# A hybrid attention and recurrence layer: activation stores on GpSimd's DMA queue, weight casts inside the first mixer chunk, the second recurrence recorded ahead of the second attention

## The diff under test

- The stores of q, xl and gl in A and of the output in D are issued by GpSimd instead of SyncE; q gets four staging buffers instead of two.
- Stream W is gone. In chunk D0 each weight tile is loaded from float32 DRAM by a casting DMA on GpSimd, used, and stored from the buffer to bfloat16 DRAM, also by GpSimd; chunks D1 to D7 load that copy through SyncE.
- In A the rope load of each later tile waits for the fourth square of the tile before it; at the start the `w_in` loads wait for squares of x from the second load on (before: from the third).
- C1 is recorded before B1 and no longer waits for attention outputs of B1. The doubled buffers lie in the memory of C alone and are used from D1 on (`LATE = 1`).
- The scheduler's model and its priorities change: 0.4 us instead of 0.06 us for an issue on SyncE, one modelled DMA channel for each of the two issuing engines, and B0 ahead of C0, and both ahead of A1, on TensorE. `gate` stays 0.

```diff
-        a_left = [sum(o["stream"][0] == "A" for o in ops)]
+        a_left = {k: sum(o["stream"] == k for o in ops) for k in ("A0", "A1")}
...
-                if a_left[0] > self.gate:
+                if a_left["A0"] > 0 or a_left["A1"] > self.gate:
...
-                cand = [6, 7]
+                cand = [6, 7] if a_left["A1"] == 0 else [6, 7, 2, 3]
...
-                ch = 1 if o["stream"] == "W" else 0
-                f = max(s + cost + 2.0, dma_free[ch]) + o["nbytes"] / (100e3 if ch else 180e3)
+                ch = 1 if o["eng"] == "pool" else 0
+                f = max(s + cost + 2.0, dma_free[ch]) + o["nbytes"] / 180e3
...
-        qst = [RA.alloc([128, 512], BF16) for _ in range(2)]
+        qst = [RA.alloc([128, 512], BF16) for _ in range(4)]
...
-                     after=[] if n < 2 else [sqid[2 * min(3, n - 2)]])
+                     after=[] if n < 1 else [sqid[2 * min(3, n - 1)]])
...
-                     writes=[("rope", tc % 2)], dma="rope%d" % (tc % 2), cost=0.06, nbytes=1 << 19)
+                     writes=[("rope", tc % 2)], dma="rope%d" % (tc % 2), cost=0.4, nbytes=1 << 19,
+                     after=[sqid[3]] if sqid else [])
...
-                        P.op("sp", lambda e: e.dma_start(out=q_d[sq][fc, tc], in_=qst[o]),
-                             reads=[("qst", o)], writes=[("qd", sq, fc, tc)], dma="qst%d" % o, cost=0.06, nbytes=131072)
+                        P.op("pool", lambda e: e.dma_start(out=q_d[sq][fc, tc], in_=qst[o]),
+                             reads=[("qst", o)], writes=[("qd", sq, fc, tc)], dma="qst%d" % o, cost=0.6, nbytes=131072)
...
-                    P.op("sp", lambda e: e.dma_start(out=dst, in_=stg[b]), reads=[("stg", b)], writes=[key],
-                         dma="stg%d" % b, cost=0.06, nbytes=262144)
+                    P.op("pool", lambda e: e.dma_start(out=dst, in_=stg[b]), reads=[("stg", b)], writes=[key],
+                         dma="stg%d" % b, cost=0.6, nbytes=262144)
...
-        def rec_W():
-            P.stream = "W"
-            jobs = []
-            for h in range(2):
-                jobs.append((wo_s[h * 512:(h + 1) * 512], w_out[h * 512:(h + 1) * 512], [("wos", o) for o in range(h * 4, h * 4 + 4)], 512 * 1024))
-            for f in range(0, NFC, 2):
-                sl = slice(f * 128, (f + 2) * 128)
-                jobs.append((wg_s[sl], w_gate[sl], [("wgs", f), ("wgs", f + 1)], 256 * 1024))
-                jobs.append((wu_s[sl], w_up[sl], [("wus", f), ("wus", f + 1)], 256 * 1024))
-            for o in range(8):
-                sl = slice(o * 128, (o + 1) * 128)
-                jobs.append((wd_s[sl], w_down[sl], [("wds", o)], 128 * DFF))
-            spots = ticks[0][16:] + ticks[1]
-            for n, (dst, src, keys, ne) in enumerate(jobs):
-                g = n % 4
-                P.op("pool", lambda e, dst=dst, src=src: e.dma_start(out=dst, in_=src),
-                     writes=keys + [("wcast", g)], dma="wcast%d" % g, cost=1.0, nbytes=ne * 4,
-                     after=[spots[n * len(spots) // len(jobs)]])
...
-        RL = Region(arena, RB_.start, AD0)
+        RL = Region(arena, RCC.start, AD0)
...
-        BC_KEYS = ([("Pb", i) for i in range(3)] + [("qb", i) for i in range(2)] + [("osb", i) for i in range(2)]
-                   + [("smb", i) for i in range(2)] + ["xlp", "zg", "lro"]
-                   + [(n, i) for n in ("xc", "xcb") for i in range(2)]
-                   + [(n, u) for n in ("ua", "ut", "us") for u in UNITS])
+        C_KEYS = (["xlp", "zg", "lro"] + [(n, i) for n in ("xc", "xcb") for i in range(2)]
+                  + [(n, u) for n in ("ua", "ut", "us") for u in UNITS])
         dc = {"g": 0, "d": 0, "o": 0, "t": 0, "s": 0, "r": 0, "ng": 6, "nd": 2, "nt": 2}
-        LATE = 3
-
-        def w_slot(src, key, n):
+        LATE = 1
+
+        def w_load(g, buf, key, group, src, dst, dkey, n):
+
+            rows = slice(n * 128, (n + 1) * 128)
+            flat = buf.rearrange("p a b -> p (a b)")
+            nb = buf.shape[1] * 32768
+            if g == 0:
+                P.op("pool", lambda e: e.dma_start(out=flat, in_=src[rows]),
+                     writes=[key], dma=group + "c", cost=0.6, nbytes=nb * 2)
+                P.op("pool", lambda e: e.dma_start(out=dst[rows], in_=flat),
+                     reads=[key], writes=[(dkey, n)], dma=group + "s", cost=0.6, nbytes=nb)
+            else:
+                P.op("sp", lambda e: e.dma_start(out=flat, in_=dst[rows]),
+                     reads=[(dkey, n)], writes=[key], dma=group, cost=0.4, nbytes=nb)
+
+        def w_slot(g, src, dst, dkey, n):
             sl = dc["g"] % dc["ng"]
             dc["g"] += 1
-            P.op("sp", lambda e: e.dma_start(out=wr[sl].rearrange("p a b -> p (a b)"), in_=src[n * 128:(n + 1) * 128]),
-                 reads=[(key, n)], writes=[("wr", sl)], dma="wr%d" % sl, cost=0.06, nbytes=262144)
+            w_load(g, wr[sl], ("wr", sl), "wr%d" % sl, src, dst, dkey, n)
             return sl
...
-                wl = w_slot(wo_s, "wos", oc)
+                wl = w_slot(g, w_out, wo_s, "wos", oc)
...
-                for T, wsrc, wk in ((G, wg_s, "wgs"), (U, wu_s, "wus")):
-                    sl = w_slot(wsrc, wk, fc)
+                for T, wsrc, wdst, wk in ((G, w_gate, wg_s, "wgs"), (U, w_up, wu_s, "wus")):
+                    sl = w_slot(g, wsrc, wdst, wk, fc)
...
-                P.op("sp", lambda e, oc=oc, sl=sl: e.dma_start(out=wdb[sl].rearrange("p a b -> p (a b)"),
-                                                               in_=wd_s[oc * 128:(oc + 1) * 128]),
-                     reads=[("wds", oc)], writes=[("wdb", sl)], dma="wd%d" % sl, cost=0.06, nbytes=720896)
+                w_load(g, wdb[sl], ("wdb", sl), "wd%d" % sl, w_down, wd_s, "wds", oc)
...
-                P.op("sp", lambda e, i=i, oc=oc: e.dma_start(out=outT3[:, oc, g0:g0 + 512], in_=ot[i]),
-                     reads=[("ot", i)], dma="ot%d" % i, cost=0.06, nbytes=262144)
+                P.op("pool", lambda e, i=i, oc=oc: e.dma_start(out=outT3[:, oc, g0:g0 + 512], in_=ot[i]),
+                     reads=[("ot", i)], dma="ot%d" % i, cost=0.6, nbytes=262144)
...
-        P.op("pool", lambda e: e.dma_start(out=Wg, in_=w_rgi), writes=["Wg"], dma="c_wg", cost=1.0, nbytes=1 << 20)
+        P.op("pool", lambda e: e.dma_start(out=Wg, in_=w_rgi), writes=["Wg"], dma="c_wg", cost=1.0, nbytes=1 << 20,
+             after=[ticks[0][4]])
         rec_C(0, ((), (), (), ()))
         rec_B(0)
         rec_A(1)
-        rec_W()
+        rec_C(1, ((), (), (), ()))
         rec_B(1)
-        rec_C(1, [[fin[1][n]] for n in (0, 4, 8, 12)])
         P.handoff(D_EARLY, A_KEYS)
-        P.handoff(D_LATE, BC_KEYS)
+        P.handoff(D_LATE, C_KEYS)
...
-            return {"K": 0, "A0": 0.5, "A1": 1, "C0": 2, "B0": 3, "C1": 3.2, "B1": 3.5}.get(s, 4)
+            return {"K": 0, "A0": 0.5, "B0": 1, "A1": 2, "C0": 1.5, "C1": 3.2, "B1": 3.5}.get(s, 4)
```

More of the change, by code:

```diff
@@ L148, in banks_for @@
             elif t.kind == "S1":
-                cand = [2]
+                cand = [2] if a_left["A1"] == 0 else [0]
             elif t.kind == "O":
@@ L254, in order @@
             if o["stream"][0] == "A":
-                a_left[0] -= 1
-                if a_left[0] == self.gate:
+                a_left[o["stream"]] -= 1
+                if held and a_left["A0"] == 0 and a_left["A1"] <= self.gate:
                     for j in held:
                         ready[j] = max(ready[j], s)
-                        arrive(j)
+                        b_seen[0] = True
+                        avail[ops[j]["eng"]].append(j)
+                    held.clear()
             for j in succ[i]:
@@ L488, in build @@
         P.stream = "K"
-        P.op("sp", lambda e: e.dma_start(out=PR, in_=prm), writes=["PR"], dma="c_prm", cost=0.06, nbytes=36000)
+        P.op("sp", lambda e: e.dma_start(out=PR, in_=prm), writes=["PR"], dma="c_prm", cost=0.4, nbytes=36000)
         P.op("pool", lambda e: e.dma_start(out=cm_bf, in_=cmat), writes=["cm"], dma="c_cm", cost=1.0, nbytes=262144)
@@ L525, in build @@
                   + [("xsq", b) for b in range(4)]
-                  + [(n, b) for n in ("sqb", "rsb", "qnb", "qst") for b in range(2)]
-                  + [("stg", b) for b in range(4)])
+                  + [(n, b) for n in ("sqb", "rsb", "qnb") for b in range(2)]
+                  + [(n, b) for n in ("stg", "qst") for b in range(4)])
         def load_w_in(sqid):
@@ L546, in load_x @@
                                                           in_=xT3[:, 2 * i:2 * i + 2, g0:g0 + 512]),
-                         writes=[("xin", i)], dma="xin%d" % i, cost=0.06, nbytes=1 << 19)
+                         writes=[("xin", i)], dma="xin%d" % i, cost=0.4, nbytes=1 << 19)
                 P.op("sp", lambda e: e.dma_start(out=ropet[tc % 2], in_=rope[:, :, tc * 512:tc * 512 + 512]),
-                     writes=[("rope", tc % 2)], dma="rope%d" % (tc % 2), cost=0.06, nbytes=1 << 19)
```

(28 more changed lines are left out.)

## The computation

```python
u = rms_norm(h, norm_mix)                                 # x: (16, 2048, 1024) float32
q, k, v, xl, gl = split(u @ w_in)                         # 512 | 128 | 128 | 512 | 512
q, k = rope(rms_norm(q, q_norm)), rope(rms_norm(k, k_norm))
attn_out = softmax(q k^T / 8) v                           # 8 query heads, 2 kv heads, head 64, no mask
xc = conv4(xl)                                            # centred depthwise convolution
for direction in (forward, backward):                     # gated linear recurrence, by scan
    r, i = sigmoid(xc @ w_r + b_r), sigmoid(xc @ w_i + b_i)
    a = exp(-8 r softplus(-lam)); y += scan(a, sqrt(1 - a*a) * i * xc)
lru_out = y * gelu(gl)
h = h + concat(rms_norm(attn_out), rms_norm(lru_out)) @ w_out
u = rms_norm(h, norm_ffn)                                 # SwiGLU channel mixer, d_ff = 2816
h = h + (silu(u @ w_gate) * (u @ w_up)) @ w_down
```

## Baseline

| what | value |
|---|---|
| time, median of 3 runs | 2148.61 us (2141.56 to 2152.28) |
| the profiled execution | 2146.48 us, span 2144.9 us |
| TensorE (PE) busy | 1841.4 us, 86% |
| ScalarE (ACT) busy | 1075.1 us, 50% |
| VectorE (DVE) busy | 906.6 us, 42% |
| GpSimd (POOL) busy | 187.9 us, 9% |

### One profiled run, no edit

The page is one execution under the profiler, slowest core; times in us unless marked ns, Lnnn a source line. Parts: engine busy times, 40 slices in busy tenths (PEclk is TensorE's granted clock), DMA queues, the critical chain, the costliest instruction groups (busy, mean ns, idle before and its releaser), DMA issues.

```text
span 2144.9 us, 24585 instructions; the slowest of 8 cores (2107.9 to 2144.9 us)
## 1 busy us (share of the span) xinstructions
PE 1841.4 (86%) x8113; PEld 729.9 (34%) x8272; DVE 906.6 (42%) x1159; ACT 1075.1 (50%) x1345; POOL 187.9 (9%) x132
## 2 busy tenths in 40 slices
PE   5846668646899998889888887899999999999999
PEld 2422234111233332223222332343444444444444
DVE  3537955454331214443544531534343433534342
ACT  3737756867887889888989510212120211212110
POOL 1003400242000001112111100000000000000000
PEclk9977889767999999999999999899999999999999
DMA  9685867666232222333421577347657475474642
GB/s 193 186 154 142 170 165 149 168 122 145 76 97 79 78 73 71 102 105 109 133 76 54 156 200 217 117 133 228 192 176 253 139 213 189 133 236 138 188 150 94
DMA packets 146919, 310.98 MB, mean 145 GB/s; under 512 B 18096, under 2 KB 30512, under 8 KB 146128
## 3 DMA queue, kind: packets, MB, share of 16 engines
q1 hardware_dynamic: 143312, 285.72, 44.2%
q0 software_dynamic: 3488, 23.69, 7.8%
HBM read 282.44 MB, written 69.99 MB: 164 GB/s over the span
## 4 chain that ended last, share of the span: by engine, by line
PE 66%; DMA 14%; ACT 8%; issue 5%; DVE 4%; SPq 1%; POOL 1%; POOLq 0%; DVEq 0%; ACTq 0%
PE ps_all L477 51%; PE ps_all L771 9%; PE ps_all L734 6%; DMA xl_d<-arena 4%; DMA arena<-xT 3%; ACT arena L739 2%; DMA arena<-rs_d 2%; DVE arena L806 2%; ACT arena L819 1%; DMA arena<-xl_d 1%; DMA arena<-wd_s 1%; DVE arena L842 1%; DMA arena<-gl_d 1%; ACT arena L832 1%; POOL arena L801 1%
## 5 line engine op out<-in xcount | busy, mean ns | idle before, releaser
L477 PE MATMUL ps_all<-arena 128*128 128x512 bf16 (+1 forms) x6065 | 1432.2, 380 | 212.3 <-ACT arena L819 25.5
L477 PEld LDWEIGHTS ps_all<-arena 128*128 128x128 bf16 x6224 | 608.3, 100 | 935.8 <-issue 328.8
L739 ACT ACTIVATE arena<-ps_all 128x1024 bf16<-128x1024 f32 x512 | 517.3, 1032 | 91.6 <-PE ps_all L771 73.2
L771 PE MATMUL ps_all<-arena 128*65 128x512 bf16 x1024 | 397.6, 411 | 9.0 <-DVE arena L747 5.6
L981 ACT ACTIVATE arena<-ps_all 128x512 f32<-128x512 f32 x176 | 104.9, 597 | 569.0 <-PE ps_all L477 551.2
L734 PE MATMUL ps_all<-arena 64*128 64x512 bf16 x1024 | 209.5, 404 | 78.1 <-ACT arena L739 69.8
L983 DVE SCALAR_TENSOR_TENSOR arena<-arena,ps_all 128x512 f32<-128x512 f32 x176 | 120.5, 686 | 288.6 <-ACT arena L981 287.0
L986 DVE SCALAR_TENSOR_TENSOR arena<-arena,ps_all 128x512 bf16<-128x512 f32 x176 | 120.8, 687 | 131.0 <-PE ps_all L477 126.2
L771 PEld LDWEIGHTS ps_all<-arena 128*65 128x65 bf16 x1024 | 106.2, 113 | 175.2 <-issue 133.5
L734 PEld LDWEIGHTS ps_all<-arena 64*128 64x128 bf16 x1024 | 52.7, 93 | 299.5 <-issue 299.5
L960 ACT ACTIVATE arena<-arena 128x512 bf16<-128x512 f32 x64 | 39.9, 637 | 150.5 <-DVE arena L954 120.1
(11 more groups left out here) (50 smaller groups left out, 746.4 us busy)
## 6 DMA issues: line engine op xcount, KB each, us to landing
arena<-wd_s SPq DMA_DIRECT2D x64, 704.0 KB, 5.9
arena<-wg_s SPq DMA_DIRECT2D x176, 256.0 KB, 3.1
arena<-wu_s SPq DMA_DIRECT2D x176, 256.0 KB, 3.1
arena<-xT SPq DMA_DIRECT2D x64, 512.0 KB, 8.1
arena<-wo_s SPq DMA_DIRECT2D x64, 256.0 KB, 3.1
outT<-arena SPq DMA_DIRECT2D x64, 256.0 KB, 5.6
xl_d<-arena SPq DMA_DIRECT2D x32, 256.0 KB, 7.6
gl_d<-arena SPq DMA_DIRECT2D x32, 256.0 KB, 3.6
```

The costliest lines, as they stand in the source:

```text
L477: P.op("pe", lambda e: e.matmul(t.ap(n) if ap is None else ap(t), lhsT=lhsT, rhs=rhs, start=start, stop=stop), reads=reads, writes=[t], co ...
L739: P.op("act", lambda e: e.activation(out=pb, in_=T.ap(1024), func=AF.Exp, scale=0.125), reads=[T], writes=[("Pb", si % 3)], cost=c_act(102 ...
L771: P.op("pe", lambda e, u=u, V=V: e.matmul(O.ap(1024)[0:65, u * 512:(u + 1) * 512], lhsT=V[:, stl, :], rhs=pb[:, u * 512:(u + 1) * 512], st ...
```

## Forecast, written ahead of the run

TensorE was taken to bound the kernel behind about 600 us, landing transfers the first 500 us, where gain must come. 2148 - 75 - 15 + 25 = 2073, rounded up to 2080 us for replacement waits, range 2025 to 2150 us.

## Timing with the edit

The kernel now needs 3.8% less time.

The change makes the kernel faster. The ratio to the kernel before is 0.962, 95% interval 0.9582 to 0.9657; the runs compared took 2061.66, 2065.62 and 2066.93 us, against 2141.56 to 2152.28 us before. Three further runs of the kernel after (2316.53 to 2350.15 us), in which the cores of one or both dies had a lower granted clock, are left out of the comparison. The profiled execution took 2065.62 us, span 2064.1 us, the slowest core being core 7.

A forecast was written before the change was run, and what follows sets the result against it.

The forecast's parts named there:

- The step that said the casts make the front wait for landing stores and loads: First 560 us: landings compete with the weight casts; removing two thirds of stores' 90 us, a fifth of loads' 76, saves 75.
- The step that credited part of those 75 us to taking the stores off SyncE's list: Front, first 500 us: stores off SyncE's list, together with the casts gone, were to save 75 us; no separate share given.
- The charge of 25 us for casting inside the first chunk: First chunk: some 140 of 168 us of casting-queue time return, plus stores; attention fills part of the gaps, costing 25 us.
- The rival case: First chunk starved by GpSimd's in-order list: 95 us more tail, about 2170 us; chance of slower by over 0.5%: 0.20.
- The 15 us for the early recurrence and the doubled buffers: Second recurrence moved early into a stretch with TensorE half busy, plus doubled buffers: together a gain of 15 us.

## Afterwards

### Why the prediction was right, and which terms were off

The time of 2065 us lies 15 us from the forecast of 2080 us, and within its range. The main cause is the move of the weight casts out of the projections. Made alone in the kernel before, it took the time from 2143.06 to 2084.53 us, ratio 0.9728 (all ratios are to the kernel before), and attention then started at 331.1 us instead of 389.5 us. Put back alone into the kernel after, the casts raised its ratio from 0.962 to 0.9967.

- The step that said the casts make the front wait for landing stores and loads was right. In the first 560 us of the chain of waits those landings held 90 us (xl stores) and 76 us (loads of x and xl), and I forecast 75 us less. With the casts alone moved, the xl stores and xl loads left the chain, the loads of x grew from 47 to 61 us, and other work took up part of the room: the net was 58 us. The store of an xl tile then landed in 2.9 us instead of 8.6 us, and VectorE waited 10.7 instead of 61.2 us for stores of q.
- The step that credited part of those 75 us to taking the stores off SyncE's list was wrong. With them back on SyncE the kernel after took 2061.72 us, ratio 0.9631, and with the casts alone moved the stores stayed on SyncE and still landed early. SyncE's list was not what held them; the landing was. The Trainium skill's page "DMA: Bandwidth & Descriptors", section "Issuing engines are not separate DMA queues", says that transfers issued by sync, scalar or gpsimd run on the same 16 DMA engines and that spreading them only saves issue time; this pair of runs agrees, 0.9631 against 0.962.
- The charge of 25 us for casting inside the first chunk holds in the order of work that the new scheduling gives and not in the old one. Moving the casts alone in the kernel before cost nothing there: the first mixer activation and the first output addition lie 272.6 us apart (555.3 to 827.9 us), against 272.5 us (622.7 to 895.2 us) in the kernel before, and attention and tail (the time behind attention) together take 1754 against 1755 us. The DMA engines were busy only 0.29 of the time between 600 and 1200 us of the kernel before, so the casts had room; that this is why they cost nothing was not tried. In the kernel after, the charge was about right: with the casts put back over the projections, attention and tail took 1625 to 1636 us on the cores whose clock in the tail was 1.00, against 1640 to 1657 us in the kernel after, some 20 us. The rival case, a first chunk starved by GpSimd's list with 95 us more tail, did not occur: the tail shrank by 61 us.
- The 15 us for the early recurrence and the doubled buffers were the term sized worst. With doubled buffers only from the fourth chunk, the kernel after has ratio 0.981, so using them from the second chunk (with the next chunk's loads and output projection recorded earlier, which the same setting does) is worth 0.019, about 40 us. TensorE then idles 38 of the 925 us behind attention at a clock of 0.98, with them 15 of 882 us at 1.00. The early recurrence by itself is worth nothing: with the recurrence late again as well, the ratio is 0.9798. By the kernel's text, it frees the memory in which the doubled buffers lie; no run has early buffers with a late recurrence. I had read it as filling a half-idle stretch.
- These two parts do not stand by themselves: early recurrence and early buffers alone in the kernel before gave 0.9983, with the second recurrence's last scan at 748.3 us, against 606.7 us in the kernel after, and the mixer's first activation at 746.9 us instead of the 622.7 us of the kernel before.
- One term was missing. From the kernel before with only the casts moved (0.9728) to the kernel after with recurrence and buffers late again (0.9798), the time rises by 0.7%, about 15 us. Between the two lie the new scheduler costs and priorities, the stores' place and the small waits together. Attention then starts at 399 us instead of 331 us, with 16 instead of 6 of the recurrence's scans done before it, and is 52 us shorter (751.2 against 803.5 us). So the front's gain was spent on doing the recurrence first. Which of those parts costs the 15 us was not tried. The projections' stores are unlikely, since in the kernel after their issuer makes no difference; the first chunk's casting, free in the old order and some 20 us in the new, is of that size, but is not shown to be the cause.

As steps from one kernel to the next, the ratios go 0.9728 for the casts, +0.007 for the rest of the front, +0.001 for the early recurrence and -0.019 for the buffers, to 0.962. The steps follow one another, so that they add up confirms nothing, and in another order they differ: the casts were worth 0.027 (58 us) in the kernel before and 0.035 (about 74 us) in the kernel after. The closeness of the forecast is in part luck. Front and first chunk were forecast at 75 - 25 = 50 us and gave, along this path, 58 less 15 us, two errors that nearly cancelled; the buffers at 15 us gave about 40, and that made the kernel faster than forecast.

### What to carry to other kernels

Bulk work that is needed late, such as converting weights, belongs where the DMA engines are idle, here attention with a DMA share of 0.29 (where it cost nothing in one order of work and some 20 us in the other), and not beside a stage whose stores and loads end the chain of waits, even if no engine computes for it. When a wait ends on a landing, ask what else is in flight before changing who issues it: here the issuing engine made no difference in the kernel after, and the company cost the kernel before 58 us. And a gain in one stage can appear in another, because a fixed order fills the room with other work; compare where a stage starts and how much of the other streams is done by then.

### What the hardware showed beyond expectation

The DRAM-to-DRAM casts moved in long packets and were dear per byte written. Between 100 and 400 us of the kernel before, the software queue took 32.7% of 300 us on 16 engines, 98 us, for 13.44 MB in 782 packets: 7.3 us per MB and 17 KB a packet. The hardware queue took 119 us for 33.75 MB in 19221 packets, 3.5 us per MB and 1.8 KB a packet. Cast into on-chip memory and stored from there, the weights went in shorter packets, and took more time in all, not less. This is the software queue of the kernel with only the casts moved, from 450 to 850 us, with casts and stores of the gate and up weights:

```profile
q0 software_dynamic: 10880, 27.01, 31.5%
...
arena<-w_gate POOLq DMA_DIRECT2D x22, 256.0 KB, 4.6
...
wg_s<-arena POOLq DMA_DIRECT2D x22, 256.0 KB, 3.7
```

It is 126 us for 27.01 MB in 10880 packets: 2.5 KB a packet and 4.7 us per MB moved. But each weight is counted twice there, once as it is loaded and once as it is stored, so a MB of converted weights took about 9.3 us, against 7.3 us before. Over the whole kernel the software queue's time grew from 167 us (7.8% of 2144.9 us) to 206 us (9.9% of 2085.4 us). The move gained by its place and not by cheaper casting. That a small store waits behind long packets of a cast would fit the xl store's landing of 8.6 us, but not the gl store's, of the same size, in 2.9 us; no run here shows the order of packets on an engine, so this stays an inference. The Trainium skill's page "DMA: Bandwidth & Descriptors", section "SWDGE vs HWDGE vs iDMA", calls a packet the DMA engine's context-switching boundary, preferably of at most 4096 bytes. The casts' 17 KB for each packet that the profile counts, worked out from the rows, lies well above that, and the 2.5 KB of the split casts below it; no run shows that the two count the same packets.
